# Expert weights in runs of eight rows, and an expert's 96 rows split as 64 + 32 on TensorE

## The chip, the cores and the metric

One core of a Trainium2 chip runs the whole program. The metric is the device time of one execution in microseconds. The kernel before took 1596.36 us as the median of three runs (1589.17 to 1611.37).

## What is computed

One decoder layer for 512 prompt tokens and 8 x 4 sample tokens, 544 rows of 1024 float32 numbers. Each row goes through a modulated norm, a mixing sub-layer (two kinds of attention, for the samples with a paged cache of 4096 positions), and a mixture of experts. The change touches the last part alone:

```python
def hier_moe(h, lw):
    ...
    for g in range(N_GROUPS):                                   # 4 groups of 8 experts
        a = jnp.einsum('td,edf->tef', t, lw['w_gate'][g])       # d = 1024, f = 256
        u = jnp.einsum('td,edf->tef', t, lw['w_up'][g])
        act = jax.nn.silu(a) * u * combine[:, g, :, None]
        y = y + jnp.einsum('tef,efd->td', act, lw['w_down'][g])
    return y.reshape(b, s, d)
```

Each token uses two of the 32 experts, with weights `combine`; for all other experts `combine` is zero. All is float32. One expert's gate, up and down weights are 1 MB each, 96 MB for all.

## The kernel before

The kernel is written engine by engine, each with its own instruction list and explicit semaphores. It first computes modulation, projections and attention, then the router, and then runs over the 32 experts.

**Routing.** The router finds two experts for each token, and every expert has a table of at most CAP = 96 tokens. The normed rows `h2` are written to HBM as rows of 1024 (`h2_copy`, L774 to L780: PE transposes them into PSUM, ScalarE copies them out, SP stores them).

**Weights.** `load_expert` (L409) issues three loads per expert on SP: gate and up into one buffer `wgu[q]`, seen as 8 x 512 columns (256 of gate, 256 of up for each k), and down into `wdn[q]`. Row d of gate and up lies on partition d mod 128, at k = d // 128, so a partition's piece of one load is 8 runs of 1 KB. There are four such buffers (q = 0 to 3). Experts 0 and 1 are loaded during attention, 2 and 3 during routing; the load of expert n + 4 is issued when `down` of expert n is done (L426).

**The steps of an expert.** GpSimd gathers the expert's rows from HBM (`rows_load`, L554). TensorE works in this order (`step`, L1407): `gate_up(n)`, the transposes of the next expert's rows `rows_T(n + 1)`, `down(n - 1)`, and the transposes `act_T(n)` of this expert's gate and up. VectorE takes the transposed rows into `hgT` (L1950), ScalarE copies the gate-and-up result from PSUM (L796), after `act_T` ScalarE takes the silu (L802) and VectorE the product with up (L1954, L1955). After `down`, ScalarE (`y_main`, L811) and VectorE (`y_sides`, L1959) copy the result to `ysb`, and GpSimd stores the rows (L560).

**The shape on TensorE.** The 96 rows are stationary, in pieces; the weights stream. TensorE can hold narrower tiles side by side on groups of its columns; here every tile is 128 x 32, so four matmuls run on four quarters of the columns. In `gate_up`, for each of 8 k, the three groups of 32 rows stream the first 384 of the 512 columns, one group per quarter, and the fourth quarter takes the last 128 columns for the three groups one after the other (L1364 to L1368). `down` does likewise with 768 and 256 of its 1024 columns, for 2 k (L1376 to L1393). The transposes are 128 x 128. All matmuls are recorded at line 850 and all transposes at line 853, the lines of their helpers. A float32 matmul appears as two MATMUL records with a LDWEIGHTS each.

**What TensorE waits for.** `step` waits for the three loads of the expert (L1409), the transposed rows (L1410), the copy of the last gate-and-up result (L1412), and before `down` for the activations (L1402) and for the copies of the previous `down` (L1404).

Of the kernel before, what the change touches and what calls it, by code (L numbers as in the profile page):

```python
# [16 lines left out]
ALU = mybir.AluOpType  # L17
ACT = mybir.ActivationFunctionType
AX = mybir.AxisListType

P = 128
D = 1024
KD = D // P
# [13 lines left out]
NG, NE, F = 4, 8, 256  # L37
EXP = NG * NE
CAP = 96
SIDE = CAP // 32  # L40
GW, DW = 2 * F * SIDE // 4, D * SIDE // 4
OB = 128
KB = 1 - (CAP - TOK) // OB
OVER = 2 * TOK // (CAP + 1)
# [6 lines left out]
HQ = H * NS  # L51
CIN = QL + KL + R + H
ORDER = [PT] + list(range(PT))
QD = D // 4
# [91 lines left out]
def layer(nc, a, o, cst, where, h2_rows, slot_rows, y_rows, cst2, where2):  # L146
# [3 lines left out]
    with ExitStack() as ctx:  # L150
        ps = ctx.enter_context(nc.psum_tensor("ps", [P, 4096], F32))
# [7 lines left out]
        def sb(n, at=None):  # L159

            r, off = at or (region(n), 0)
            return r[:, off:off + n]

        def plus(at, n):
            return at[0], at[1] + n

        def split(v, **k):
            (key, n), = k.items()
            return v.rearrange(f"p (a {key}) -> p a {key}", **k)
# [3 lines left out]
        def sem(name):  # L173
            if name not in s:
                s[name] = ctx.enter_context(nc.semaphore(name))
            return s[name]

        def bank(i, n=512):
            return ps[:, 512 * i:512 * i + n]
# [108 lines left out]
        h2r = [xn2[0], xn2[1], yt[0], yt[1], gbs]  # L288
# [4 lines left out]

        EW = plus(SCR, 15400)
        wgu = [split(sb(KD * 2 * F, at), b=2 * F) for at in (ZF0, QA0, SCR, plus(SCR, 6144))]
        wdn = [split(sb(2 * D, at), b=D) for at in (plus(ZF0, 4096), EW, plus(SCR, 4096), plus(SCR, 10240))]
        hg = [sb(D, plus(EW, 2048)), sb(D, plus(EW, 3072))]
        gu_s, act_s = sb(GW, plus(EW, 4096)), split(sb(2 * CAP, plus(EW, 4480)), b=CAP)
        actT = split(sb(2 * CAP, plus(EW, 4672)), b=CAP)
        hgT = split(sb(KD * CAP, HT0), b=CAP)  # L300
        ysb = [sb(D, plus(HT0, D)), sb(D, plus(HT0, 2 * D))]
        pair = [[sb(D, plus(SCR, D * (2 * t + j)) if t < PT else plus(ZF0, D * j)) for j in range(2)] for t in range(NT)]
# [24 lines left out]
        rows = [P] * PT + [RS]  # L327
# [8 lines left out]
        def _(sp):  # L336
# [65 lines left out]
            sp.dma_start(wr[:, :, 0:NG], a["w_group_router"][0].rearrange("(k p) g -> p k g", p=P)).then_inc(sem("wr_in"), 16)  # L402
            sp.dma_start(wr[:, :, NG:36], a["w_expert_router"][0].rearrange("(k p) g e -> p k (g e)", p=P)).then_inc(sem("wr_in"), 16)

            wg = a["w_gate"].rearrange("l g e (k p) f -> (l g e) p k f", p=P)
            wu = a["w_up"].rearrange("l g e (k p) f -> (l g e) p k f", p=P)
            wd = a["w_down"].rearrange("l g e (k p) n -> (l g e) p k n", p=P)

            def load_expert(e, q, done):  # L409
                for src, dst in ((wg, wgu[q][:, :, 0:F]), (wu, wgu[q][:, :, F:2 * F]), (wd, wdn[q][:, :, :])):  # L410
                    sp.dma_start(dst, src[bass.ds(e, 1)].rearrange("e p k f -> (e p) k f")).then_inc(done, 16)

            for q in range(2):
# [17 lines left out]
            with sp.If(flag > 0):  # L431
                sp.wait_ge(sem("down"), EXP)
                for m in range(OVER):
                    if m:
                        sp.wait_ge(sem("down"), EXP + 2 * m)
                    e = sp.value_load(olisti[0:1, m:m + 1], min_val=0, max_val=EXP - 1)
# [14 lines left out]
            for t in range(NT):  # L451
                sp.wait_ge(sem("y_done"), t + 1)
                dst = o["y_prompt"][0, t * P:(t + 1) * P, :] if t < PT else o["y_sample"].rearrange("b s n -> (b s) n")
# [142 lines left out]
        def _(act):  # L596
# [27 lines left out]
            def hbank(t):  # L624
                return ps[:, 2048 + (t % 2) * 1024:2048 + (t % 2) * 1024 + 1024]
# [5 lines left out]
            for n in range(0, 20, 2):  # L631
# [3 lines left out]
                i, t = n // NT, n % NT  # L635
# [114 lines left out]
            for i, t in enumerate(ORDER):  # L750
                r = rows[t]
                act.wait_ge(sem("mixed"), i + 1)
                if t == PT:
# [4 lines left out]
                    src = hg[0][0:RS, :]  # L758
                else:
                    src = ps[:, (i % 2) * 1024:(i % 2) * 1024 + 1024]  # L760
# [13 lines left out]
            def h2_copy(t):  # L774
                act.wait_ge(sem("h2_ps"), t + 1)
                if t == 0:
                    act.wait_ge(sem("xn_used"), 2 * NT)
                    act.wait_ge(sem("sq"), 2 * NT)
                    act.wait_ge(sem("x1_done"), NT)
                act.activation(h2r[t][0:rows[t], :], hbank(t)[0:rows[t], :], ACT.Copy).then_inc(sem("h2_a"), 1)  # L780

            h2_copy(0)
            act.wait_ge(sem("router_d"), 1)
# [14 lines left out]
            def act_gate(n):  # L798
                act.wait_ge(sem("a_ps"), n + 1)
                if not (isinstance(n, int) and n == 0):  # L800
                    act.wait_ge(sem("a_taken"), n)
                act.activation(act_s[:, :, :], split(bank(3, 2 * P), b=P)[:, :, 0:CAP], ACT.Silu).then_inc(sem("silu"), 1)  # L802

            def act_out(n, q):
                act.wait_ge(sem("down"), n + 1)
# [2 lines left out]
                y_main(ysb[q % 2]).then_inc(sem("y_taken"), 1)  # L808

            def y_main(dst):  # L810
                return act.activation(split(dst[0:CAP, 0:DW], b=DW // 2), split(ps[0:CAP, 2048:3072], b=512)[:, :, 0:DW // 2], ACT.Copy)  # L811

            for q in range(4):
                act_step(q)
# [11 lines left out]
            with act.If(flag > 0):  # L826
                act.wait_ge(sem("y_out1"), 16 * (EXP // 2))
                act.wait_ge(sem("y_out0"), 16 * (EXP // 2))
                for n in range(2 * OVER):
                    act.wait_ge(sem("gu"), EXP + n + 1)  # L830
                    act.activation(gu_s, bank(2, GW), ACT.Copy).then_inc(sem("gu_taken"), 1)
                    act.wait_ge(sem("a_ps"), EXP + n + 1)
                    act.activation(act_s[:, :, :], split(bank(3, 2 * P), b=P)[:, :, 0:CAP], ACT.Silu).then_inc(sem("silu"), 1)
                    act.wait_ge(sem("down"), EXP + n + 1)
                    if n:
                        act.wait_ge(sem("y_over"), 16 * n)
                    y_main(ysb[0]).then_inc(sem("y_taken"), 1)
                act.drain()
# [9 lines left out]
        def _(pe):  # L848
            def mm(out, l, r, start=True, stop=True):
                return pe.matmul(out, l, r, start=start, stop=stop, skip_group_check=True)  # L850
# [6 lines left out]
            for k in range(KD):  # L857
                l = tr(bank(4)[:, 16 * k:16 * k + 9], cs9[0:9, k * P:(k + 1) * P])
            l.then_inc(sem("csT_ps"), 1)
            pe.wait_ge(sem("csT"), 1)  # L860
            for n in range(12):
# [3 lines left out]
                for k in range(KD):  # L865
                    l = mm(bank(6 + n % 2)[0:9, :], csT[:, k, :], ring[n % 3][:, k, :], k == 0, k == KD - 1)
                l.then_inc(sem("ring_used"), 1)
            pe.wait_ge(sem("mod_rows"), 2)
            for v, c in enumerate((0, 1, 3, 4)):
                for k in range(KD):  # L870
                    at = 16 * (KD * v + k)
                    l = tr(bank(5)[:, at:at + 9], mod[0:9, c * D + k * P:c * D + (k + 1) * P])
# [21 lines left out]
            for i in range(4):  # L894
                pe.wait_ge(sem(f"ring{ringv[12 + i][0]}"), ringv[12 + i][1])
                w = CIN if i == 0 else 512
                for t in range(NT):
# [4 lines left out]
                    for k in range(KD):  # L902
                        l = mm(bank(n % 4)[0:r, 0:w], hT[:, k, t * P:t * P + r], ring[(12 + i) % 3][:, k, 0:w], k == 0, k == KD - 1)
# [19 lines left out]
            for g in range(2):  # L923
                tb = turn()
                for h in range(4):
                    l = tr(tb[0:NOPE, h * P:(h + 1) * P], wuk[:, 4 * g + h, :])
                done(l)
            pe.wait_ge(sem("lat_norm"), 1)
            for t in range(NT):
                tb = turn()  # L930
                r = rows[t]
                for k in range(2):
                    l = tr(tb[:, k * r:(k + 1) * r], zc[0:r, t, k * P:(k + 1) * P])
                done(l)
            tb = turn()
            for t in range(PT):
                l = tr(tb[:, t * P:(t + 1) * P], ckvn[:, t, :])
# [3 lines left out]
            for t in range(PT):  # L941
                l = tr(tb[:, t * P:(t + 1) * P], krrep[:, t, :])
# [4 lines left out]
            for p in range(4):  # L947
                tr(tb[:, (2 + p) * RS:(3 + p) * RS], zf[0:RS, PT, p * P:(p + 1) * P])
                l = tr(tb[:, (6 + p) * RS:(7 + p) * RS], zf[0:RS, PT, FW + p * P:FW + (p + 1) * P])
# [34 lines left out]
            for h in range(H):  # L984
                l = tr(tb[:, h * RS:(h + 1) * RS], qrrep[0:RS, h, :])
# [376 lines left out]

            def gate_up(q):
                for k in range(KD):  # L1364
                    for g in range(SIDE):
                        mm(bank(2)[HQ * g:HQ * g + HQ, 0:GW], hgT[:, k, HQ * g:HQ * g + HQ], wgu[q][:, k, 0:GW], k == 0, k == KD - 1)
                    for g in range(SIDE):
                        l = mm(bank(2)[CAP:P, g * P:(g + 1) * P], hgT[:, k, HQ * g:HQ * g + HQ], wgu[q][:, k, GW:2 * F], k == 0 and g == 0, k == KD - 1)  # L1368
                return l

            def act_T():
                for k in range(SIDE):
                    l = tr(bank(3)[:, k * P:(k + 1) * P], gu_s[:, k * P:(k + 1) * P])
                return l

            def down(q):  # L1376
                def main(k, half):
                    for g in range(SIDE):
                        l = mm(bank(4 + half)[HQ * g:HQ * g + HQ, 0:DW // 2], actT[:, k, HQ * g:HQ * g + HQ],
                               wdn[q][:, k, half * (DW // 2):(half + 1) * (DW // 2)], k == 0, k == 1)  # L1380
                    return l

                def side(k, g):
                    return mm(bank(4 + g // 2)[CAP:P, g % 2 * F:g % 2 * F + F], actT[:, k, HQ * g:HQ * g + HQ],
                              wdn[q][:, k, DW:D], k == 0 and g % 2 == 0, k == 1)

                for k in range(2):
                    main(k, 0)
                    side(k, 0)
                    side(k, 1)  # L1390
                    main(k, 1)
                    l = side(k, 2)
                return l  # L1393

            def step_rows(n, q):
# [58 lines left out]
        def _(dve):  # L1454
# [24 lines left out]
            def hbank(t):  # L1479
                return ps[:, 2048 + (t % 2) * 1024:2048 + (t % 2) * 1024 + 1024]  # L1480
# [469 lines left out]
                return cp(hgT[:, :, :], split(ps[:, 0:D], b=P)[:, :, 0:CAP])  # L1950

            def act_in():
                up = split(bank(3, GW), b=P)
                tt(actT[:, 0, :], act_s[:, 0, :], up[:, 2, 0:CAP], ALU.mult)  # L1954
                return tt(split(actT[:, 1, :], b=HQ), split(act_s[:, 1, :], b=HQ), up[:, :, CAP:P], ALU.mult)  # L1955

            def y_sides(dst):
                for g in range(SIDE):
                    l = cp(dst[HQ * g:HQ * g + HQ, DW:D], bank(4 + g // 2)[CAP:P, g % 2 * F:g % 2 * F + F])  # L1959
                return l  # L1960

            def y_edge(n, q):
# [106 lines left out]
```

## Time and profile before

| | before |
|---|---|
| median of three runs | 1596.36 us |
| the profiled execution | 1596.38 us |
| its span, first to last instruction | 1594.5 us |
| TensorE matmuls busy | 1352.7 us (85% of the span) |
| TensorE weight loads busy | 874.4 us (55%) |
| VectorE busy | 531.6 us (33%) |
| ScalarE busy | 317.3 us (20%) |
| GpSimd busy | 226.0 us (14%) |
| read from HBM | 319.13 MB |
| mean granted TensorE clock | 0.931 |

The share of busy time of an engine is an average over the whole span. Matmuls are pipelined and the ends of their records are modelled, so that a record's length is more than the time until the next one can start; what one costs is read from the distance between starts.

### The profile page before, as it was taken

The page shows a single profiled execution, that of the slowest core. Times are in us where ns is not written, and L with a number is a line of the kernel's source. Part 1 is how long each engine was busy: PE and PEld are TensorE (multiplying, and loading weights), DVE is VectorE, ACT ScalarE, POOL GpSimd, SP SyncE. Part 2 cuts the span into 40 slices and gives each one's busy share as a digit, 9 for nine tenths or more (in the row PEclk, how much of TensorE's full clock was granted, in tenths as well). Part 3 has the DMA queues.
Part 4 walks back from the last instruction along what each step waited for, and adds up shares of the span by engine and source line. Part 5 has one row for each costly group of instructions (what it writes and reads, how often), then busy time and mean ns, then how long its engine had stood idle before and what let it go on. Part 6 is the DMA issues. An engine that isn't in the chain of part 4 may idle for free. (4 is left out here: it accounts for less than half of the span.)

```text
span 1594.5 us, 32797 instructions
## 1 busy us (share of the span) xinstructions
PE 1352.7 (85%) x14265; PEld 874.4 (55%) x14265; DVE 531.6 (33%) x1321; ACT 317.3 (20%) x698; POOL 226.0 (14%) x258
## 2 busy tenths in 40 slices
PE   4989997839899898989898998989854999899881
PEld 1225342426566666656666666664544877777770
DVE  0122002444344444444444444443330222222226
ACT  2001002002323232323223232322210111111112
POOL 1000000011121212121221212110003111111110
PEclk8998999769999999999999999999956999999995
DMA  9880201018474848476573847466060999999964
GB/s 303 290 288 0 85 0 56 10 68 319 163 280 150 285 157 288 160 271 223 189 282 149 285 163 270 145 215 217 0 214 16 316 320 323 310 325 323 314 188 175
DMA packets 135269, 324.33 MB, mean 203 GB/s; under 512 B 17478, under 2 KB 84886, under 8 KB 117603
## 3 DMA queue, kind: packets, MB, share of 16 engines
q1 hardware_dynamic: 106380, 157.38, 29.9%
q0 software_dynamic: 28768, 165.20, 29.2%
q8 instruction: 93, 1.52, 0.4%
q14 instruction: 28, 0.23, 0.0%
HBM read 319.13 MB, written 19.66 MB: 212 GB/s over the span
## 5 line engine op out<-in xcount | busy, mean ns | idle before, releaser
L850 PE MATMUL ps<-region 128*32 128x128 f32 (+8 forms) x11932 | 1036.3, 347 | 102.5 <-DMA region<-in_w_down_dram 22.7
L850 PEld LDWEIGHTS ps<-region 128*32 128x32 f32 (+4 forms) x11932 | 614.1, 120 | 465.6 <-issue 356.3
L853 PE MATMUL ps<-region 128*128 128x128 f32 (+3 forms) x2333 | 380.0, 294 | 107.5 <-DMA region<-h_rows,region 24.2
L853 PEld LDWEIGHTS ps<-region 128*128 128x128 f32 (+3 forms) x2333 | 267.0, 149 | 220.9 <-issue 148.2
L1661 DVE COPY region<-ps 128x512 f32<-128x512 f32 x128 | 88.5, 692 | 149.0 <-PE ps L853 149.0
L668 ACT ACTIVATE region<-ps 128x512 f32<-128x512 f32 x128 | 76.6, 598 | 309.3 <-PE ps L853 309.3
L492 POOL DMA_INDIRECT region<-in_cache_fox_v_dram,region x64 | 60.0, 938 | 336.1 <-PE ps L850 238.5
L1950 DVE COPY region<-ps 128x768 f32<-128x768 f32 x32 | 30.7, 958 | 211.7 <-PE ps L853 211.7
L492 POOL DMA_INDIRECT region<-in_cache_fox_k_dram,region x64 | 60.3, 942 | 203.8 <-PE ps L853 127.6
L692 ACT ACTIVATE region<-ps,region 128x128 f32<-128x128 f32 (+3 forms) x64 | 33.8, 528 | 183.3 <-DVE region L1695 99.2
L560 POOL DMA_INDIRECT y_rows<-region x32 | 30.0, 937 | 263.7 <-DVE region L1959 252.2
L1959 DVE COPY region<-ps 32x256 f32<-32x256 f32 x96 | 41.0, 427 | 65.4 <-PE ps L850 64.5
L796 ACT ACTIVATE region<-ps 128x384 f32<-128x384 f32 x32 | 15.8, 493 | 230.0 <-PE ps L850 230.0
L1517 DVE COPY region<-ps 128x512 f32<-128x512 f32 (+2 forms) x10 | 6.7, 671 | 130.9 <-PE ps L850 130.9
L811 ACT ACTIVATE region<-ps 96x768 f32<-96x768 f32 x32 | 25.8, 807 | 105.7 <-PE ps L850 105.7
L492 POOL DMA_INDIRECT region<-in_cache_fox_logf_dram,region x8 | 7.7, 968 | 231.4 <-DVEq L1621 229.2
L1469 DVE TENSOR_TENSOR region<-ps,region 9x512 f32<-9x512 f32 x12 | 8.1, 679 | 93.9 <-PE ps L850 93.9
L1708 DVE RECIPROCAL region<-region 128x1 f32<-128x1 f32 x64 | 10.5, 164 | 85.4 <-PE ps L850 85.4
L1690 DVE TENSOR_TENSOR ps<-ps,region 128x128 f32<-128x128 f32 x64 | 19.2, 300 | 54.0 <-PE ps L850 52.1
L555 POOL DMA_INDIRECT region<-h_rows,region x32 | 31.0, 969 | 22.4 <-PE ps L853 12.7
L637 ACT ACTIVATE region<-ps 128x512 f32<-128x512 f32 (+3 forms) x10 | 5.7, 573 | 126.0 <-PE ps L850 126.0
L673 ACT ACTIVATE region<-ps 128x512 f32<-128x512 f32 x32 | 19.1, 596 | 57.7 <-PE ps L853 57.7
(236 smaller groups left out, 548.5 us busy)
## 6 DMA issues: line engine op xcount, KB each, us to landing
region<-in_w_gate_dram SPq DMA_DIRECT2D x32, 1024.0 KB, 10.5
region<-in_w_up_dram SPq DMA_DIRECT2D x32, 1024.0 KB, 14.0
region<-in_w_down_dram SPq DMA_DIRECT2D x32, 1024.0 KB, 15.2
region<-in_w_ada_dram SPq DMA_DIRECT2D x12, 2048.0 KB, 8.0
region<-in_w_in_dram SPq DMA_DIRECT2D x3, 2048.0 KB, 8.1
region<-in_x_prompt_dram SPq DMA_DIRECT2D x2, 2048.0 KB, 12.3
region<-in_w_o_dram SPq DMA_DIRECT2D x4, 1024.0 KB, 4.8
region<-y_rows SPq DMA_DIRECT2D x8, 512.0 KB, 6.3
```

What stands on the lines that cost most here:

```text
L492: pool.indirect_dma_start(out=dst, out_offset=None, in_=rows_, in_offset=bass.IndirectOffsetOnAxis(ap=index, axis=0)).then_inc(done, 16)
L555: return pool.indirect_dma_start(out=hg[q][0:CAP, :], out_offset=None, in_=h2_rows, in_offset=bass.IndirectOffsetOnAxis(ap=index, axis=0), ...
L560: return pool.indirect_dma_start(out=y_rows, in_=ysb[q][0:CAP, :], in_offset=None, out_offset=bass.IndirectOffsetOnAxis(ap=index, axis=0), ...
L668: act.activation(kTs[:, (c % 2) * CJ + j % CJ, :], tb, ACT.Copy).then_inc(*took(("k", j)))
L692: act.activation(Pp[i % 2][:, 0:n], bank(i % 2, n), ACT.Exp, bias=nm[:, i:i + 1], scale=MLA_SCALE if i % 2 == KIND_M else 1.0, accum_out=p ...
L811: return act.activation(split(dst[0:CAP, 0:DW], b=DW // 2), split(ps[0:CAP, 2048:3072], b=512)[:, :, 0:DW // 2], ACT.Copy)
L850: return pe.matmul(out, l, r, start=start, stop=stop, skip_group_check=True)
L853: return pe.transpose(out, in_, ident[0:in_.shape[0], 0:in_.shape[0]])
L1661: cp(kTs[:, (c % 2) * CJ + j % CJ, :], tb).then_inc(*took(("k", j)))
L1690: nxt(tt(sc[:, qb * P:n], sc[:, qb * P:n], C["causal"], ALU.add))
L1950: return cp(hgT[:, :, :], split(ps[:, 0:D], b=P)[:, :, 0:CAP])
L1959: l = cp(dst[HQ * g:HQ * g + HQ, DW:D], bank(4 + g // 2)[CAP:P, g % 2 * F:g % 2 * F + F])
```

## The change

Gate and up are dealt to the partitions in runs of eight rows: row d lies on partition d // 8, at k = d mod 8. A partition's piece of one load is then one run of 8 KB in HBM, and gate and up each get one half of the buffer, so it is one run there too. To match, the ScalarE copy of `h2` writes its columns in the order (k, partition), reading PSUM with a step of 8 elements. The down weights keep their layout.

On TensorE the 96 rows are split as 64 + 32. The 64 rows are one 128 x 64 tile: gate streams on the lower half of the columns, up on the upper half. The 32 rows are four 128 x 32 tiles, one per quarter, each with 128 of the 512 columns of gate and up. `down` is split in the same way. `act_T` stays three transposes of 128 columns; after them each 128 columns hold 64 of gate and 64 of up, so silu and product are one instruction each.

```diff
-SIDE = CAP // 32
-GW, DW = 2 * F * SIDE // 4, D * SIDE // 4
+LO = 64
+GW = F + P
...
+        wgate = [v.rearrange("p k f -> p (k f)")[:, 0:KD * F].rearrange("p (k f) -> p k f", f=F) for v in wgu]
+        wup = [v.rearrange("p k f -> p (k f)")[:, KD * F:].rearrange("p (k f) -> p k f", f=F) for v in wgu]
...
-            wg = a["w_gate"].rearrange("l g e (k p) f -> (l g e) p k f", p=P)
-            wu = a["w_up"].rearrange("l g e (k p) f -> (l g e) p k f", p=P)
+            wg = a["w_gate"].rearrange("l g e (p k) f -> (l g e) p k f", k=KD)
+            wu = a["w_up"].rearrange("l g e (p k) f -> (l g e) p k f", k=KD)
...
-                for src, dst in ((wg, wgu[q][:, :, 0:F]), (wu, wgu[q][:, :, F:2 * F]), (wd, wdn[q][:, :, :])):
+                for src, dst in ((wg, wgate[q][:, :, :]), (wu, wup[q][:, :, :]), (wd, wdn[q][:, :, :])):
...
-                act.activation(h2r[t][0:rows[t], :], hbank(t)[0:rows[t], :], ACT.Copy).then_inc(sem("h2_a"), 1)
+                act.activation(split(h2r[t][0:rows[t], :], b=P), hbank(t)[0:rows[t], :].rearrange("p (a k) -> p k a", k=KD), ACT.Copy).then_inc(sem("h2_a"), 1)
...
-                return act.activation(split(dst[0:CAP, 0:DW], b=DW // 2), split(ps[0:CAP, 2048:3072], b=512)[:, :, 0:DW // 2], ACT.Copy)
+                act.activation(dst[0:LO, 0:512], bank(4)[0:LO, :], ACT.Copy)
+                return act.activation(dst[0:LO, 512:D], bank(4)[LO:2 * LO, :], ACT.Copy)
...
                 for k in range(KD):
-                    for g in range(SIDE):
-                        mm(bank(2)[HQ * g:HQ * g + HQ, 0:GW], hgT[:, k, HQ * g:HQ * g + HQ], wgu[q][:, k, 0:GW], k == 0, k == KD - 1)
-                    for g in range(SIDE):
-                        l = mm(bank(2)[CAP:P, g * P:(g + 1) * P], hgT[:, k, HQ * g:HQ * g + HQ], wgu[q][:, k, GW:2 * F], k == 0 and g == 0, k == KD - 1)
+                    for u, w in enumerate((wgate[q], wup[q])):
+                        mm(bank(2)[LO * u:LO * u + LO, 0:F], hgT[:, k, 0:LO], w[:, k, :], k == 0, k == KD - 1)
+                    for c in range(4):
+                        w = wgate[q] if c < 2 else wup[q]
+                        l = mm(bank(2)[HQ * c:HQ * c + HQ, F:GW], hgT[:, k, LO:CAP], w[:, k, c % 2 * P:c % 2 * P + P], False, k == KD - 1)
...
                 for k in range(2):
-                    main(k, 0)
-                    side(k, 0)
-                    side(k, 1)
-                    main(k, 1)
-                    l = side(k, 2)
+                    for u in range(2):
+                        mm(bank(4)[LO * u:LO * u + LO, :], actT[:, k, :], wdn[q][:, k, 512 * u:512 * u + 512], k == 0, k == 1)
+                    for c in range(4):
+                        l = mm(bank(5)[HQ * c:HQ * c + HQ, 0:QD], actT[:, 2, HQ * k:HQ * k + HQ], wdn[q][:, k, QD * c:QD * c + QD], k == 0, k == 1)
...
-                tt(actT[:, 0, :], act_s[:, 0, :], up[:, 2, 0:CAP], ALU.mult)
-                return tt(split(actT[:, 1, :], b=HQ), split(act_s[:, 1, :], b=HQ), up[:, :, CAP:P], ALU.mult)
+                return tt(actT[:, :, :], act_s[:, :, :], split(bank(3, GW), b=P)[:, :, LO:P], ALU.mult)
...
-                for g in range(SIDE):
-                    l = cp(dst[HQ * g:HQ * g + HQ, DW:D], bank(4 + g // 2)[CAP:P, g % 2 * F:g % 2 * F + F])
+                for c in range(4):
+                    l = cp(dst[LO:CAP, QD * c:QD * c + QD], bank(5)[HQ * c:HQ * c + HQ, 0:QD])
```

## Rows read from the trace of the kernel before

**Rows 1.** Busy time by stretch: us, engines busy, granted clock, DMA share, GB/s.
```profile
core 0: us, PE busy (x) PEld busy (x) DVE busy (x) ACT busy (x) POOL busy (x), PEclk, DMA share, GB/s
1260.00:1300.00 40.00, 39.53 (x599) 32.96 (x592) 10.63 (x24) 6.07 (x12) 8.21 (x9) 1.00 1.01 330
1300.00:1500.00 200.00, 180.97 (x2640) 148.76 (x2631) 50.36 (x114) 28.84 (x57) 34.23 (x36) 0.99 0.98 319
...
360.00:379.00 19.00, 18.71 (x231) 12.35 (x231) 7.72 (x15) 6.62 (x13) 4.49 (x5) 0.96 1.00 413
```

**Rows 2.** Line 796's instructions, and the timeline's row of the second one.
```profile
L796 ACT ACTIVATE region<-ps x32: 491/493/496, 1225.7 to 1547.3; 128x384 f32<-128x384 f32 x32
...
1233.29 0.49 ACT L796 ACTIVATE region<-ps 128x384 f32<-128x384 f32 x1 [5.50 <-PE ps L850]
```

**Rows 3.** Timeline, one expert: start, us, engine, line, names, shapes, idle before.
```profile
1262.00 1.09 PE L853 MATMUL ps<-region 128*128 128x128 f32 x8
1262.11 0.49 ACT L796 ACTIVATE region<-ps 128x384 f32<-128x384 f32 x1 [4.81 <-PE ps L850]
1263.02 2.80 PE L850 MATMUL ps<-region 128*32 128x384 f32 x36
1265.75 0.31 PEld L853 LDWEIGHTS ps<-region 128*128 128x128 f32 x3 [0.41 <-issue]
1265.96 0.81 ACT L811 ACTIVATE region<-ps 96x768 f32<-96x768 f32 x1 [3.37 <-PE ps L850]
1265.98 1.31 DVE L1959 COPY region<-ps 32x256 f32<-32x256 f32 x3 [1.89 <-PE ps L850]
1266.23 5.18 PEld L850 LDWEIGHTS ps<-region 128*32 128x32 f32 x96 [0.17 <-issue]
1267.32 0.25 DVE L1954 TENSOR_TENSOR region<-region,ps 128x96 f32<-128x96 f32 x1
1271.61 1.09 PE L853 MATMUL ps<-region 128*128 128x128 f32 x8
1271.71 0.49 ACT L796 ACTIVATE region<-ps 128x384 f32<-128x384 f32 x1 [4.72 <-PE ps L850]
```

**Rows 4.** TensorE's waits from 1300 to 1500 us: us, times, longest.
```profile
PE ps L850 <- DMA region<-in_w_down_dram: 17.8, 16, 2.1
```

**Rows 5.** The expert's loads: count, KB each, us to landing.
```profile
region<-in_w_gate_dram SPq DMA_DIRECT2D x32, 1024.0 KB, 10.5
```

**Rows 6.** Timeline of single matmuls and weight loads, at and off changes of shape.
```profile
298.97 0.38 PE L850 MATMUL ps<-region 128*32 128x256 f32 x1
...
299.28 0.64 PE L850 MATMUL ps<-region 128*64 128x512 f32 x1
...
299.76 0.59 PE L850 MATMUL ps<-region 128*64 128x512 f32 x1
...
300.19 0.59 PE L850 MATMUL ps<-region 128*64 128x512 f32 x1
...
1266.03 0.27 PE L853 MATMUL ps<-region 128*128 128x128 f32 x1
...
393.63 0.16 PEld L850 LDWEIGHTS ps<-region 128*32 128x32 f32 x8 [0.17 <-issue]
393.99 0.15 PEld L850 LDWEIGHTS ps<-region 32*32 32x32 f32 x8 [0.20 <-issue]
...
303.60 0.13 PEld L850 LDWEIGHTS ps<-region 128*64 128x64 f32 x1
...
1068.15 0.32 PE L850 MATMUL ps<-region 128*64 128x32 f32 x2 [1.57 <-DVEq L1797]
```

**Rows 7.** ScalarE: a group of copies of 512 columns; its timeline around the router.
```profile
L721 ACT ACTIVATE region<-ps 64x512 f32<-64x512 f32 x8 | 4.7, 591 | 19.3 <-PE ps L853 19.3
...
1162.08 1.02 ACT L780 ACTIVATE region<-ps 128x1024 f32<-128x1024 f32 x1 [5.98 <-PE ps L853]
1168.47 0.24 ACT L788 ACTIVATE region<-region 128x40 f32<-128x40 f32 x1 [0.72 <-DVE region L1895]
```

More of the change, by code:

```diff
@@ L295, in layer @@
         wgu = [split(sb(KD * 2 * F, at), b=2 * F) for at in (ZF0, QA0, SCR, plus(SCR, 6144))]
+        wgate = [v.rearrange("p k f -> p (k f)")[:, 0:KD * F].rearrange("p (k f) -> p k f", f=F) for v in wgu]
+        wup = [v.rearrange("p k f -> p (k f)")[:, KD * F:].rearrange("p (k f) -> p k f", f=F) for v in wgu]
         wdn = [split(sb(2 * D, at), b=D) for at in (plus(ZF0, 4096), EW, plus(SCR, 4096), plus(SCR, 10240))]
         hg = [sb(D, plus(EW, 2048)), sb(D, plus(EW, 3072))]
-        gu_s, act_s = sb(GW, plus(EW, 4096)), split(sb(2 * CAP, plus(EW, 4480)), b=CAP)
-        actT = split(sb(2 * CAP, plus(EW, 4672)), b=CAP)
+        gu_s, act_s = sb(GW, plus(EW, 4096)), split(sb(2 * CAP, plus(EW, 4480)), b=LO)
+        actT = split(sb(2 * CAP, plus(EW, 4672)), b=LO)
         hgT = split(sb(KD * CAP, HT0), b=CAP)
@@ L801, in act_gate @@
                     act.wait_ge(sem("a_taken"), n)
-                act.activation(act_s[:, :, :], split(bank(3, 2 * P), b=P)[:, :, 0:CAP], ACT.Silu).then_inc(sem("silu"), 1)
+                act.activation(act_s[:, :, :], split(bank(3, GW), b=P)[:, :, 0:LO], ACT.Silu).then_inc(sem("silu"), 1)
             def act_out(n, q):
@@ L832, in _ @@
                     act.wait_ge(sem("a_ps"), EXP + n + 1)
-                    act.activation(act_s[:, :, :], split(bank(3, 2 * P), b=P)[:, :, 0:CAP], ACT.Silu).then_inc(sem("silu"), 1)
+                    act.activation(act_s[:, :, :], split(bank(3, GW), b=P)[:, :, 0:LO], ACT.Silu).then_inc(sem("silu"), 1)
                     act.wait_ge(sem("down"), EXP + n + 1)
@@ L1364, in gate_up @@
                 for k in range(KD):
-                    for g in range(SIDE):
-                        mm(bank(2)[HQ * g:HQ * g + HQ, 0:GW], hgT[:, k, HQ * g:HQ * g + HQ], wgu[q][:, k, 0:GW], k == 0, k == KD - 1)
-                    for g in range(SIDE):
-                        l = mm(bank(2)[CAP:P, g * P:(g + 1) * P], hgT[:, k, HQ * g:HQ * g + HQ], wgu[q][:, k, GW:2 * F], k == 0 and g == 0, k == KD - 1)
+                    for u, w in enumerate((wgate[q], wup[q])):
[3 more added lines that the diff above has]
+                        l = mm(bank(2)[HQ * c:HQ * c + HQ, F:GW], hgT[:, k, LO:CAP], w[:, k, c % 2 * P:c % 2 * P + P], False, k == KD - 1)
                 return l
             def act_T():
-                for k in range(SIDE):
+                for k in range(3):
                     l = tr(bank(3)[:, k * P:(k + 1) * P], gu_s[:, k * P:(k + 1) * P])
@@ L1376, in down @@
             def down(q):
-                def main(k, half):
-                    for g in range(SIDE):
[L1379 to L1385, printed above, removed]
-                for k in range(2):
-                    main(k, 0)
-                    side(k, 0)
-                    side(k, 1)
-                    main(k, 1)
-                    l = side(k, 2)
+                for k in range(2):
+                    for u in range(2):
+                        mm(bank(4)[LO * u:LO * u + LO, :], actT[:, k, :], wdn[q][:, k, 512 * u:512 * u + 512], k == 0, k == 1)
+                    for c in range(4):
+                        l = mm(bank(5)[HQ * c:HQ * c + HQ, 0:QD], actT[:, 2, HQ * k:HQ * k + HQ], wdn[q][:, k, QD * c:QD * c + QD], k == 0, k == 1)
                 return l
@@ L1952, in act_in @@
             def act_in():
-                up = split(bank(3, GW), b=P)
-                tt(actT[:, 0, :], act_s[:, 0, :], up[:, 2, 0:CAP], ALU.mult)
-                return tt(split(actT[:, 1, :], b=HQ), split(act_s[:, 1, :], b=HQ), up[:, :, CAP:P], ALU.mult)
+                return tt(actT[:, :, :], act_s[:, :, :], split(bank(3, GW), b=P)[:, :, LO:P], ALU.mult)
             def y_sides(dst):
-                for g in range(SIDE):
-                    l = cp(dst[HQ * g:HQ * g + HQ, DW:D], bank(4 + g // 2)[CAP:P, g % 2 * F:g % 2 * F + F])
+                for c in range(4):
+                    l = cp(dst[LO:CAP, QD * c:QD * c + QD], bank(5)[HQ * c:HQ * c + HQ, 0:QD])
                 return l
```

## The prediction

> **What bounds the kernel now.** I read the stretches first. The experts run from about 1218 to 1555 us. From 1260 to 1300 us, on weights fetched early, TensorE is busy 39.5 of 40 us; from 1300 to 1500 us it is busy 181 of 200 while the DMA engines show a share of 0.98 at 319 GB/s [rows 1]. Two bounds lie close together: transfers in the steady part, TensorE just below them. Then the pace: the copy of the gate-and-up result (L796) ran 32 times, from 1225.7 to 1547.3 us, 321.6 us [rows 2]. Where no weights are missing, two of these copies stand 9.61 us apart, and that step holds four pieces on TensorE: gate and up 5.38 us (1266.23 to 1271.61, where the next transposes start), transposes of the rows 1.02, down 2.73, transposes of the activations 0.48 [rows 3]. The first step, without a down, is 7.6 us. Without any missing weights the 31 steps would be 7.6 + 30 x 9.61 = 295.9 us, so 25.7 us are lost to waits. The waits' own view agrees on the culprit: from 1300 to 1500 us TensorE waits 17.8 us in 16 pieces for w_down, the last of each expert's three loads [rows 4]. The most that a faster load can give back is thus 25.7 us, 1.6% of 1596.4.
>
> **Part 1, the loads.** Per expert 2 MB of gate and up [rows 5] come in runs of 8 KB instead of 1 KB; w_down and the rows stay. The trace has no 8 KB load on this queue; the nearest rows are the cache gathers of the attention part, whose runs are 8 KB too (four positions of 2 KB): 413 GB/s at a share of 1.00, against 319 [rows 1]. At 413, gate and up take 2.10 MB / 413 = 5.1 us; w_down at 319 takes 3.3; the tokens' rows (544 tokens x 2 experts x 4 KB, in and out, over 32 experts: 0.28 MB) 0.9. That is 9.3 us, just under TensorE's 9.61. Bounds: no gain at all (319, as today), or all of the 25.7 us. It only counts if TensorE's step stays at 9.61.
>
> DMA: Bandwidth & Descriptors in the Trainium skill (Specifications) gives 512 B as the smallest transfer for line rate. By it 1 KB runs would already be at full rate and this part would give nothing. The two rows of 319 and 413 GB/s speak against that, though queue and kind of transfer differ between them.
>
> **Part 2, the shape of the matmuls.** Columns streamed do not change: before, three 32-wide groups take 384 columns each and the fourth 3 x 128; now two 64-wide halves take 256, then four quarters 128. Both are 384 per k, 8 k; down is 768 per k in both. So the floor of TensorE stays. What changes is the order: the width of the tile alternates, 64, 32, 64, 32, inside gate and up (15 changes) and inside down (3). Today all of both is 32 wide, with a change only at the transposes, four per expert.
>
> What a change costs, the trace shows elsewhere [rows 6]:
> - From 32 wide to 64 wide: a pass of 256 columns starts at 298.97, the first 64-wide pass at 299.28, 0.31 later. Passes of 512 columns of one shape follow each other in 0.43 (299.76 to 300.19), so 256 columns need 0.215; the change adds 0.095.
> - From 128 to 32 wide: 1266.03 to 1266.23, 0.20 for 128 columns that stream in 0.107; again 0.09. The weight loads show it as idle time of 0.17 to 0.41 us at each change [rows 3].
> - After a change the first pass hides no weight load: 299.28 to 299.76 is 0.48 instead of 0.43, so 0.05 for a 64-wide tile.
> - A phase just like the new one of four quarters stands in the attention part: four 32-wide tiles of 128 columns, two passes each (every fp32 matmul appears twice), from 393.63 until the next shape starts at 393.99: 0.36, its change included.
> - Two 64-wide tiles on different halves start within one recorded 0.32 us pair at 1068.15, so halves do run side by side.
>
> TensorEngine Tiling (Array Packing) in the Trainium skill (Tiling Modes, Key Properties) says that changing the tiling mode, not just the tile, drains TensorE, and its list has 128x64 and 128x32 as two modes. It gives no time for a drain; the rows' 0.09 is what this trace makes of it.
>
> The sum for gate and up: a 64-wide phase is 2 x 0.215 + 0.05 + 0.095 + 0.01 (second half's start) = 0.58; a quarter phase 0.36; 0.94 per k, 7.52 for 8, against 5.38: **+2.14 us**. For down: 2 x 0.43 + 0.05 + 0.095 + 0.01 = 1.01, and 0.36 + 2 x 0.107 = 0.575 for 256 columns; 1.585 per k, 3.17 against 2.73: **+0.44 us**. Down has six matmuls fewer per expert; that doesn't help, since columns and changes set the time. The step becomes 9.61 + 2.58 = 12.2 us. Loads need 10.7 at worst (3.42 MB at 319 GB/s), so they are hidden and the 25.7 us of waits go, whatever part 1 does. Bounds: the bare 0.095 per change with first passes free is 18 x 0.095 = 1.71 us; a whole 64-wide weight load (0.13 in the row at 303.60) instead of 0.05 in the ten 64-wide phases is 2.58 + 0.8 = 3.4.
>
> **Part 3, the copies.** ScalarE moves 2 x 64x512 instead of 96x768: the nearest row is 591 ns each, 1.18 against 0.81 us. VectorE makes four side copies instead of three: 1.75 against 1.31. One product of 192 columns replaces two of 96 (0.25 each) [rows 3, 7]. All wait only for the next use, a whole step later: the main copy starts as down ends, and the activation and the next down's wait for both copies come 8 us or more behind. Cover gone only at the last expert: +0.4 us at the end. The same number of loads is issued on SP, GpSimd's queue is unchanged, and no wait is added.
>
> **Part 4, the permuted copy of the rows.** L780 reads PSUM in steps of 8 elements. No row has such a read. As today it is 1.02 us per tile; the first stands ahead of the router's exponential and three more ahead of the second, with 0.72 us to spare [rows 7]. I take 0, since the ScalarE rows follow the elements per partition (0.59 us for 512, 1.02 for 1024); at twice the time it would be 1.0 + 3 x 1.0 - 0.7 = 3.3 us on the path. A gain is excluded, as nothing is left out.
>
> **Sum.** All 32 gate-and-ups and 32 downs are on the path: 32 x 2.58 = +82.6, -25.7 of waits, +0.4: +57.3. The profiled execution took 1596.4 us, which is the median of the runs. Forecast **1654 us**. By the bounds of part 2: 32 x 1.71 - 25.7 + 0.4 = +29 (1626), and 32 x 3.4 - 25.7 + 0.4 = +83 (1680).
>
> **Rivals.**
> 1. *No price between 64 and 32 wide.* If a change among column tiles is no change of mode, the step stays 9.61 and the loads decide: -25.7 + 0.4, 1571 us, not slower. For it: the 0.31 at 298.97 is the one direct row of 32 to 64, none of 64 to 32. Against: four kinds of change show the same 0.09. It decides against a loss below 25.3 / 32 = 0.79 us per expert, 0.044 per change, half of what is seen.
> 2. *Neither a price nor a gain.* As rival 1, but the runs of 8 KB land no faster, because the share of 0.98 is set by something else than the run's length: 1596 us. 413 GB/s speaks against it. DMA: Bandwidth & Descriptors in the Trainium skill, as cited above, points this way.
> 3. *Halves in turn.* If gate and up, which stream different weights, don't overlap, each k costs 0.43 more and each k of down 0.86: +5.2 us per expert, 1654 + 166 = 1820 us. The pair at 1068.15 speaks against it.
>
> **Chances.** Forecast 0.84, rival 1 0.11, rival 2 0.02, rival 3 0.03. A measurement of this kernel tells about 2% (32 us) from no change. The forecast lies under +32 us only at its lowest bound (0.02 of its 0.84): slower 0.85. Rival 1 gives -1.6%, so of its 0.11 only 0.02 passes -2%: faster 0.02, same 0.13. The range is the forecast's own, 1626 to 1680; it leaves out the other cases and a little of this one, together just under 2 in 10.
>
> **What would show it.** Right: steps of L796 12.2 us apart from first to last, gate and up near 7.5 and down near 3.2, idle time of the weight loads at 15 places inside gate and up, no wait for w_down, a DMA share well under 0.98. Rival 1: steps of 9.6 and no gaps inside. Rival 2: waits for w_down as before. Rival 3: gate's and up's passes one behind the other. Wrong altogether if the granted clock, 1.00 in the experts' part now, falls to half there, or if part 4's copies grow.

## The result, and the profile after

The changed kernel takes 1654.21 us (median of four runs, 1653.23 to 1671.72) against 1596.35: ratio 1.040, 95% interval 1.034 to 1.045; the two medians alone stand at 1.036. The profiled execution took 1653.23 us (span 1651.3), 56.9 us more than the one before. In some executions of most kernels here the attention part, long before the experts, holds more stretches at the lower granted clock (1.2 instead of 2.4 GHz) and the time is some 20 us longer, so that the single times given below are of the other executions, and of an experiment profiled in such a one only the experts' part is read.

The windows of the changed kernel, with the columns of [rows 1]:

```profile
1260.00:1300.00 40.00, 40.00 (x429) 15.72 (x425) 9.72 (x19) 6.52 (x13) 5.70 (x6) 1.00 0.78 287
1300.00:1500.00 200.00, 200.00 (x2153) 77.33 (x2155) 50.23 (x102) 33.65 (x67) 30.77 (x33) 1.00 0.74 278
```

The DMA share fell from 0.98 to 0.74, and TensorE's records cover all of the stretch. That is not more work: in 200 us it issued 2153 matmuls instead of 2640. A busy share that rises while the count falls suggests that the records cover waiting inside TensorE; the weight loads below show where.

The gate-and-up copy (now L798), answering to [rows 2], and the second one in the timeline:

```profile
L798 ACT ACTIVATE region<-ps x32: 491/491/492, 1227.7 to 1602.4; 128x384 f32<-128x384 f32 x32
...
1237.46 0.49 ACT L798 ACTIVATE region<-ps 128x384 f32<-128x384 f32 x1 [7.63 <-PE ps L853]
```

374.7 us instead of 321.6, so 53.1 of the 56.8 us by which the span grew lie here. The first copy comes 2.0 us later, and what follows the last takes 48.9 us instead of 47.2. No wait for w_down is left: from 1218 to 1612 us TensorE's longest wait for anything is 2.0 us, once, behind the last expert's product.

One expert of the changed kernel in the timeline (mainly TensorE's weight-load lines; matmuls are now at L853, transposes at L856), answering to [rows 3]:

```profile
1274.84 0.20 PEld L853 LDWEIGHTS ps<-region 128*64 128x64 f32 x4 [0.17 <-issue]
...
1275.85 0.16 PEld L853 LDWEIGHTS ps<-region 128*32 128x32 f32 x8 [0.81 <-issue]
1276.41 0.20 PEld L853 LDWEIGHTS ps<-region 128*64 128x64 f32 x4 [0.41 <-issue]
1277.42 0.16 PEld L853 LDWEIGHTS ps<-region 128*32 128x32 f32 x8 [0.81 <-issue]
1277.99 0.31 PEld L856 LDWEIGHTS ps<-region 128*128 128x128 f32 x3 [0.41 <-issue]
...
1278.47 0.20 PEld L853 LDWEIGHTS ps<-region 128*64 128x64 f32 x4 [0.17 <-issue]
1278.47 7.58 PE L853 MATMUL ps<-region 128*64 128x256 f32 x96
...
1279.05 0.16 PEld L853 LDWEIGHTS ps<-region 128*32 128x32 f32 x8 [0.39 <-issue]
...
1279.41 0.20 PEld L853 LDWEIGHTS ps<-region 128*64 128x64 f32 x4 [0.20 <-issue]
...
1279.99 0.16 PEld L853 LDWEIGHTS ps<-region 128*32 128x32 f32 x8 [0.39 <-issue]
...
1285.98 0.86 PEld L856 LDWEIGHTS ps<-region 128*128 128x128 f32 x8 [0.20 <-issue]
1285.98 1.09 PE L856 MATMUL ps<-region 128*128 128x128 f32 x8
1286.12 0.49 ACT L798 ACTIVATE region<-ps 128x384 f32<-128x384 f32 x1 [6.35 <-PE ps L853]
```

Before, the weight loads of gate and up were one line, 96 loads without a gap. Now the line is broken at every change of width: one phase of four 64-wide loads (1278.47), idle, one phase of eight 32-wide loads (1279.05), idle, and again. A 64-wide phase lasts 0.58 us, a quarter phase 0.36. The single MATMUL line of 7.58 us hides all this, because the ends of its records overlap. Gate and up take 7.51 us (1278.47 to 1285.98) instead of 5.38, down 3.15 (1274.84 to 1277.99) instead of 2.73.

The loads themselves land much sooner than in [rows 5], 4.8 us after their issue instead of 10.5; nobody waits for them:

```profile
region<-in_w_gate_dram SPq DMA_DIRECT2D x32, 1024.0 KB, 4.8
region<-in_w_up_dram SPq DMA_DIRECT2D x32, 1024.0 KB, 7.2
```

### The profile page after: what moved, and what is told of

Read it like the earlier page. It is cut to its first block and busy times, and to the rows that moved or that the text cites. A ratio compares the mean times of both kernels' runs of the same rounds, so it can differ in the third digit from the quotient of the medians.

```text
span 1651.3 us, 32061 instructions
## 1 busy us (share of the span) xinstructions
PE 1430.9 (87%) x13881; PEld 767.3 (46%) x13881; DVE 542.5 (33%) x1321; ACT 332.9 (20%) x730; POOL 225.9 (14%) x258
## 5 line engine op out<-in xcount | busy, mean ns | idle before, releaser
L853 PE MATMUL ps<-region 128*32 128x128 f32 (+13 forms) x11548 | 1116.5, 329 | 80.1 <-ACT region L702 18.5
L853 PEld LDWEIGHTS ps<-region 128*32 128x32 f32 (+6 forms) x11548 | 507.5, 123 | 628.5 <-issue 542.0
L856 PE MATMUL ps<-region 128*128 128x128 f32 (+3 forms) x2333 | 379.5, 293 | 107.5 <-DMA region<-h_rows,region 24.3
L856 PEld LDWEIGHTS ps<-region 128*128 128x128 f32 (+3 forms) x2333 | 266.5, 149 | 221.0 <-issue 148.3
L1950 DVE COPY region<-ps 32x256 f32<-32x256 f32 x128 | 53.9, 421 | 81.8 <-PE ps L853 80.5
L798 ACT ACTIVATE region<-ps 128x384 f32<-128x384 f32 x32 | 15.7, 491 | 258.6 <-PE ps L853 258.6
L813 ACT ACTIVATE region<-ps 64x512 f32<-64x512 f32 x32 | 18.9, 591 | 118.9 <-PE ps L853 118.9
L1701 DVE RECIPROCAL region<-region 128x1 f32<-128x1 f32 x64 | 10.5, 164 | 85.3 <-PE ps L853 85.3
```

Of the source, the lines that this page charges most:

```text
L856: return pe.transpose(out, in_, ident[0:in_.shape[0], 0:in_.shape[0]])
L1950: l = cp(dst[LO:CAP, QD * c:QD * c + QD], bank(5)[HQ * c:HQ * c + HQ, 0:QD])
```

## The experiments

The theory: each change of tile width on TensorE costs about 0.14 us, and 18 of them per expert turn a step bound by loads into a longer one bound by TensorE. Rival A: 64-wide tiles are slow in themselves. Rival B: the loss comes from the new loads or the permuted copy.

**The same, in quarters.** Every 64-wide tile becomes two 32-wide ones, with the same outputs in the same places:

```diff
-for u, w in enumerate((wgate[q], wup[q])):
-    mm(bank(2)[LO * u:LO * u + LO, 0:F], hgT[:, k, 0:LO], w[:, k, :], k == 0, k == KD - 1)
+for c in range(4):
+    w = (wgate[q], wup[q])[c // 2]
+    mm(bank(2)[HQ * c:HQ * c + HQ, 0:F], hgT[:, k, c % 2 * HQ:c % 2 * HQ + HQ], w[:, k, :], k == 0, k == KD - 1)
...
-for u in range(2):
-    mm(bank(4)[LO * u:LO * u + LO, :], actT[:, k, :], wdn[q][:, k, 512 * u:512 * u + 512], k == 0, k == 1)
+for c in range(4):
+    mm(bank(4)[HQ * c:HQ * c + HQ, :], actT[:, k, c % 2 * HQ:c % 2 * HQ + HQ],
+       wdn[q][:, k, c // 2 * 512:c // 2 * 512 + 512], k == 0, k == 1)
```

> The new kernel, with each 128x64 tile cut into two 128x32 tiles: same loads, same columns, same places in PSUM, no change of width inside gate and up or down. Theory (each change of width costs about 0.14 us, and 18 of them per expert make the loss): gate and up 8 x (2 x 0.215 + 2 x 0.109) + 0.15 = 5.3 us, down 2.7, step 9.6 us, about 1654 - 32 x 2.58 = 1572 us, with hardly a wait for loads if 2 MB of gate and up need about 5 to 6 us. Rival A (64-wide tiles themselves are slow, each or side by side): also about 1572, since none is left. Rival B (the new loads or the permuted copy of the rows make the loss): stays near 1654.

> The kernel with every tile 32 wide and runs of 8 KB once more, for an interval. Theory: its experts' part is 25 us shorter than the old kernel's (step 9.56 against 10.4 on average), about 1571 us, ratio 0.984. Rival (what the experts' part saves is given back elsewhere, for example by more stretches at the lower granted clock ahead of it): ratio 1.0.

The first set of four runs leaves one time to read, 1567.4 us (the median of all four is 1591.77). The second gave a ratio of 0.985 to the old kernel, 0.981 to 0.989, with times of 1563 to 1576 us. From the second, the copies of the gate-and-up result, one expert in the timeline, and TensorE's waits between 1300 and 1500 us:

```profile
L798 ACT ACTIVATE region<-ps x32: 490/491/491, 1222.6 to 1519.1; 128x384 f32<-128x384 f32 x32
```

```profile
1262.94 5.14 PEld L853 LDWEIGHTS ps<-region 128*32 128x32 f32 x128 [0.17 <-issue]
...
1268.28 0.86 PEld L856 LDWEIGHTS ps<-region 128*128 128x128 f32 x8 [0.20 <-issue]
```

```profile
PE ps L853 <- DMA region<-in_w_down_dram: 1.6, 3, 0.7
```

The weight loads are one unbroken line again, 128 instead of 96, and gate and up take 5.34 us (1262.94 to 1268.28): 32 more loads cost nothing. The experts' part is 296.5 us, 25.1 shorter than before the change and 78.2 shorter than after it. Rival B falls: loads and copy are the new ones, and the loss is gone. The phases still follow each other in the same order and write to the same places, so that alternating between them is not the price either; only the width differs. Rival A still stands.

**The old loads, the new tiles.** `wgate` and `wup` become views of the old buffer, the load and the copy of the rows are the old ones:

```diff
-wg = a["w_gate"].rearrange("l g e (p k) f -> (l g e) p k f", k=KD)
+wg = a["w_gate"].rearrange("l g e (k p) f -> (l g e) p k f", p=P)
...
-act.activation(split(h2r[t][0:rows[t], :], b=P), hbank(t)[0:rows[t], :].rearrange("p (a k) -> p k a", k=KD), ACT.Copy)
+act.activation(h2r[t][0:rows[t], :], hbank(t)[0:rows[t], :], ACT.Copy)
```

> The new kernel's tiles with the old kernel's loads (runs of 1 KB) and the plain copy of the rows. Theory: the step is TensorE's 12.16 us, above the 10.7 us that loads in short runs need, so they are hidden: 1654 us, within 5. Rival A: the same. Rival B (the loss is in the loads or the copy): back near 1596.

1649.46 us, ratio to the old kernel 1.035 (1.028 to 1.043). Its experts' part is as long as that of the changed kernel, to 0.1 us:

```profile
L798 ACT ACTIVATE region<-ps x32: 490/490/491, 1220.2 to 1594.9; 128x384 f32<-128x384 f32 x32
```

So with these tiles the runs of 8 KB are worth nothing; they are hidden. (The few us less lie ahead of the experts, whose first copy comes 7.5 us earlier.) The old loads, too, now land early, so that most of the fall from 10.5 to 4.8 us seen above comes from the longer step and not from the longer runs:

```profile
region<-in_w_gate_dram SPq DMA_DIRECT2D x32, 1024.0 KB, 5.6
```

**The same tiles, fewer changes.** First all 64-wide tiles of the 8 k, then all quarters, in down too; then, as a step between, the k of gate and up in pairs:

```diff
-for k in range(KD):
-    for u, w in enumerate((wgate[q], wup[q])):
-        mm(...64-wide, k...)
-    for c in range(4):
-        l = mm(...quarter c, k...)
+for k0 in range(0, KD, 8):                    # 2 in the run with pairs
+    for k in range(k0, k0 + 8):
+        for u, w in enumerate((wgate[q], wup[q])):
+            mm(...64-wide, k...)
+    for k in range(k0, k0 + 8):
+        for c in range(4):
+            l = mm(...quarter c, k...)
```

> The new kernel with the same matmuls in another order: in gate and up all 64-wide ones for 8 k, then all quarters; in down likewise. Changes of width inside fall from 15 + 3 to 1 + 1. Theory: gate and up 16 x 0.215 + 0.15 + 16 x 0.109 + 0.14 = 5.5 us, down 2.9, step 9.85 us, 1654 - 32 x 2.3 = 1580 us. Rival A (64-wide tiles are slow, not the change): the same tiles are all there, so 1654. Rival B: 1654.

> As the new kernel, but in gate and up the k go in pairs: two k of 64-wide tiles, then two k of quarters; down as it is. 8 changes of width fewer per expert. Theory: 8 x 0.145 = 1.16 us less per expert, step 11.0 us, 1654 - 37 = 1617 us, half way between the new kernel and the one with a single change. Rival A and B: 1654.

With one change in each: ratio 0.991 (0.986 to 0.996), six times at 1575 to 1585 us and one at 1594. With pairs: 1.014 (1.007 to 1.021), times of 1613 to 1620. The copies of the kernel with one change, then of the one with pairs:

```profile
L798 ACT ACTIVATE region<-ps x32: 491/491/492, 1225.0 to 1528.4; 128x384 f32<-128x384 f32 x32
```

```profile
L798 ACT ACTIVATE region<-ps x32: 491/491/492, 1248.1 to 1587.0; 128x384 f32<-128x384 f32 x32
```

Gate and up of the kernel with one change, in the timeline:

```profile
1256.64 3.22 PEld L853 LDWEIGHTS ps<-region 128*64 128x64 f32 x32 [0.17 <-issue]
...
1260.25 1.69 PEld L853 LDWEIGHTS ps<-region 128*32 128x32 f32 x64 [0.39 <-issue]
1262.13 0.86 PEld L856 LDWEIGHTS ps<-region 128*128 128x128 f32 x8 [0.20 <-issue]
```

Rival A falls: the same 32 loads of 64-wide tiles run through without a gap, and gate and up take 5.49 us with one change instead of 7.51 with fifteen. The steps read from the copies are a straight line in the number of changes. (The first step, without a down, takes 9.77, 8.61, 7.75 and 7.58 us in the four kernels; what is left of each line of copies is 30 steps, which are all alike but for the quarters' last six, where loads are late.)

| changes of width inside gate and up and down | step, us | per change |
|---|---|---|
| 18 (the changed kernel) | 12.16 | |
| 10 (pairs) | 11.01 | (12.16 - 11.01) / 8 = 0.144 |
| 2 (one change in each) | 9.86 | (11.01 - 9.86) / 8 = 0.144 |
| 0 (quarters) | 9.56 | (9.86 - 9.56) / 2 = 0.15 |

**Quarters on the old loads.** The fourth corner: 32-wide tiles as above, runs of 1 KB and the plain copy as above.

> Every tile 32 wide as in the kernel with quarters, but with the old loads in runs of 1 KB and the plain copy of the rows. Theory (without changes of width TensorE needs 9.56 us, and loads in short runs 10.4 to 10.7, so the loads set the step again): the old kernel's pace, 1594 us, with about 20 us of waits for w_down. Rival (the gain of the quarters against the old kernel comes from the order of the matmuls, not from the loads): about 1570 us.

Of its ten runs one is to be read by its time, 1594.06 us; the others took 1613 to 1620, and the ratio of 1.012 (1.008 to 1.016) rests on them as well, so that it says little. The experts' part and its waits, from 1300 to 1500 us, say more:

```profile
L798 ACT ACTIVATE region<-ps x32: 491/491/492, 1249.1 to 1567.5; 128x384 f32<-128x384 f32 x32
```

```profile
PE ps L853 <- DMA region<-in_w_down_dram: 17.7, 16, 1.8
```

318.4 us, near the old kernel's 321.6, and the waits of [rows 4] are back, 17.7 us in 16 pieces. Of the 25.1 us that the quarters gain, 21.9 are gone without the runs of 8 KB. The other 3.2 remain: 1.5 is a step that is 0.05 us shorter (9.56 against 9.61, 30 times), the rest a little less waiting.

**What the loads alone need.** In the quarters' kernel and in the old one gate and up take only the first 4 of 8 k, so that TensorE needs only 7.0 us per expert (half of gate and up is left out):

```diff
-for k in range(KD):
+for k in range(KD // 2):
```

> The kernel with every tile 32 wide and runs of 8 KB, where gate and up take only the first 4 of 8 k, so that TensorE needs 7.0 us per expert and the loads alone set the step. Part 1 of the prediction (413 GB/s for gate and up, 319 for the rest): 9.3 us per step. If the run's length does not matter: 10.7.

> The old kernel with runs of 1 KB, where gate and up take only the first 4 of 8 k; TensorE needs 7.0 us per expert. The loads set the step at 10.7 us, as 3.42 MB at 319 GB/s. If TensorE's streaming slows the loads today, less, about 9.5.

The window from 1300 to 1500 us, first with runs of 8 KB, then of 1 KB (columns of [rows 1]), and the waits of the one with 8 KB there:

```profile
1300.00:1500.00 200.00, 157.51 (x2167) 88.41 (x2159) 61.97 (x125) 41.67 (x83) 37.99 (x40) 0.91 0.91 342
```

```profile
1300.00:1500.00 200.00, 149.88 (x1800) 113.25 (x1794) 50.47 (x114) 28.80 (x57) 35.21 (x38) 0.91 1.00 323
```

```profile
PE ps L856 <- DMA region<-h_rows,region: 22.1, 8, 4.2
PE ps L853 <- DMA region<-in_w_down_dram: 18.4, 10, 3.3
```

At 3.42 MB per expert the rates give 10.6 us for 1 KB and 10.0 for 8 KB. The first was expected at 10.7. The second was expected at 9.3 and missed, but 10.0 is not what the loads need: the quarters' kernel, with all 8 k, moved 354 GB/s in the same window, 9.7 us per expert:

```profile
1300.00:1500.00 200.00, 198.38 (x3568) 123.17 (x3561) 61.99 (x125) 42.00 (x84) 39.89 (x42) 1.00 0.93 354
```

While the DMA engines are busy they move 342 / 0.91 = 376 GB/s with runs of 8 KB, which would be 9.1 us per expert. The rate over the busy share in this window puts every profile into one of two groups, whatever its tiles: 370 to 381 GB/s with runs of 8 KB (the changed kernel 278 / 0.74 = 376), 323 to 333 with runs of 1 KB (the old kernel 319 / 0.98 = 326, the new tiles on the old loads 283 / 0.85 = 333). The runs grew in HBM and in the buffer at once; which end counts is not shown. With 8 KB the engines are not kept busy, and TensorE waits in turns for w_down and for the gathered rows. That this chain holds the loads up is likely but was not tested, and what would keep the queue full was not tried.

**Two changes fewer.** In the quarters' kernel the transposes of the activations go right behind those of the rows, and down after both:

```diff
+pe.wait_ge(sem("gu_taken"), n + 1)
+if not first:
+    pe.wait_ge(sem("a_taken"), n)
+act_T().then_inc(sem("a_ps"), 1)
 if not first:
     step_down(n - 1, (q - 1) % 4)
-pe.wait_ge(sem("gu_taken"), n + 1)
-...
-act_T().then_inc(sem("a_ps"), 1)
```

> The kernel with every tile 32 wide, and in each step the transposes of the activations right behind those of the rows, with down after both: two changes between 128 and 32 wide fewer per expert. Theory (each change costs about 0.12 to 0.14 us wherever it stands): step 9.56 - 0.25 = 9.3 us, 8 us less than the kernel with quarters, about 1563 us. Rival (loads bind at once, since gate and up at 8 KB, w_down and rows need about 9.3 us): steps of 9.5 us or more with waits for w_down, and no gain.

Ratio 0.985 (0.981 to 0.988), the same as the quarters'; times of 1567 to 1570 us. The copies and the waits from 1300 to 1500 us:

```profile
L798 ACT ACTIVATE region<-ps x32: 490/490/491, 1247.8 to 1545.3; 128x384 f32<-128x384 f32 x32
```

```profile
PE ps L853 <- DMA region<-in_w_down_dram: 6.2, 8, 1.4
```

Both sides were half right. The first full steps are 9.27 us apart, so the two changes are worth 0.29 us. After eleven of them TensorE begins to wait for w_down, the other 19 steps average 9.9, and the part takes 297.5 us, no less than the quarters' 296.5: the loads set the pace. The same figure says something of the quarters' kernel. Its step of 9.56 is under 9.9 too; 24 full steps keep to it, and four of the last six take 9.9 to 10.4 us. So the weights fetched ahead carry it nearly to the end of 32 experts. In a longer loop, which was not run, it too would go at the pace of the loads, as an estimate from these steps 9.9 us against 10.7 for the old kernel's last 24.

## Why the prediction was right

Forecast 1654 us, measured 1654.21. The mechanism and every large term came as forecast; that the total agrees to 0.2 us is luck, since smaller terms were off by up to 1.4 us and cancelled. The steps:

- **What a change of width costs.** The forecast took 0.095 us for the change and 0.05 for the first 64-wide pass from a handful of rows [rows 6], together 0.145. The row that looked farthest off, the attention part's four quarters with 32x32 behind them, gave 0.36 for a quarter phase, and 0.36 is what every quarter phase of gate and up takes. Measured per change: 0.144. One argument was weaker than it was put: "four kinds of change" were said to show the same 0.09, but the rows give that price twice (0.095 and 0.09); the others are the phase of 0.36, which is 0.145 over its columns, and idle times. TensorEngine Tiling (Array Packing) in the Trainium skill (Tiling Modes, Key Properties) lists 128x64 and 128x32 as two modes and says that switching drains TensorE. The traces agree: the idle time stands at each switch and is gone where no switch is left.
- **The step.** Gate and up +2.14 forecast, +2.13 measured; down +0.44 forecast, +0.42 measured; the step 12.2 forecast, 12.16 measured. Gate and up do run side by side on their halves (rival 3): in turn, a 64-wide phase would take 0.43 more than its 0.58.
- **The waits.** 25.7 us of waits for w_down were to go, whatever the loads do. They went, with the new loads and with the old ones.
- **The copies.** ScalarE's pair and VectorE's four lie under the step; the tail after the last copy of gate and up grew by 1.7 us. The forecast had 0.4 for the copies there; they count twice. The last down starts 0.38 us later behind the transposes of the activations, because ScalarE's longer copy of the expert before stands ahead of the last silu, and VectorE's last copies take 0.42 us more. The rest is the two longer downs that fall in this tail.
- **The permuted copy.** 1.03 us per tile instead of 1.02, taken as 0. Right, though no row had shown such a read:

```profile
1160.55 1.03 ACT L782 ACTIVATE region<-ps 128x1024 f32<-128x1024 f32 x1 [5.97 <-PE ps L856]
```

- **The loads.** The one large term that was mis-sized, and hidden: 9.3 us per expert were forecast for runs of 8 KB, 9.7 to 10.0 were measured. The 413 GB/s were taken from gathers at a share of 1.00; these loads, with w_down in 4 KB runs and the rows between, reach 376 while busy and 342 to 354 on average. Runs of 1 KB moved 323 GB/s at a share of 1.00, so the length of the run does count here. DMA: Bandwidth & Descriptors in the Trainium skill (Specifications) has transfers at line rate from 512 B up. These runs differ from that.
- **Small errors that cancelled.** The first gate and up took 3.4 us more than before, not 2.1: it spent some 6 of its 10.2 us at the lower granted clock, the old kernel's some 3 of 6.9 (clock 0.50 from 1218 to 1220 us, 0.57 to 1222, then 1.00). The prediction had taken 1.00 for the whole of the experts' part, which was not so before either. Against it, the experts' part began 1.4 us earlier.

Rival 1 (1571 us) described what the change would have given without the price: the quarters' kernel is that case, forecast 1571, and it took 1563 to 1576. That its loads were sized at 9.3 us did no harm only because the weights fetched ahead cover the difference over 32 experts.

## What to carry to other kernels

Count the changes of tile shape on TensorE, not only columns and matmuls: at 0.144 us each, 18 of them cost this kernel 83 us in a loop of 32, where splitting the same work into more but equal tiles cost nothing. If shapes must be mixed, run all of one shape before the other. And before a transfer is made faster, ask which engine stands just below it: some 25 us was all that could be won here, and it was won once TensorE's step stayed the old one.

## What the runs showed that was not expected

The price of a change follows the granted clock only a little. In the changed kernel's first gate and up the granted clock was at half, which the window shows (columns of [rows 1]; the clock is the 0.50):

```profile
1217.00:1223.00 6.00, 5.64 (x40) 1.82 (x40) 0.22 (x1) 0.00 (x0) 0.96 (x1) 0.50 0.08 22
```

The weight loads of its second k, and the first of its third, in the timeline:

```profile
1219.00 0.30 PEld L853 LDWEIGHTS ps<-region 128*64 128x64 f32 x4 [0.38 <-issue]
1220.05 0.20 PEld L853 LDWEIGHTS ps<-region 128*32 128x32 f32 x8 [0.76 <-issue]
1220.64 0.30 PEld L853 LDWEIGHTS ps<-region 128*64 128x64 f32 x4 [0.38 <-issue]
```

A 64-wide phase takes 1.05 us and a quarter phase 0.59. What the columns alone need, the first gate and up of the kernel with one change shows, also at half clock (0.50 from 1218 to 1220 us), where 64-wide passes of 256 columns follow each other without a change:

```profile
1218.36 0.26 PEld L853 LDWEIGHTS ps<-region 128*64 128x64 f32 x2 [0.16 <-issue]
1218.78 0.26 PEld L853 LDWEIGHTS ps<-region 128*64 128x64 f32 x2 [0.16 <-issue]
```

That is 0.43 for 256 columns, twice the 0.215 at full clock. So the columns of a 64-wide phase need 0.86 us and those of a quarter phase, half as many, 0.43, which leaves 0.19 and 0.16 for the change, against 0.15 and 0.145 at full clock. The columns double; the change grows by a tenth to a quarter. This is read from the few k of one gate and up; the new tiles on the old loads show the same there (1.05 and 0.58 us).
